# State space gates in chunks one to eight, squares added by GpSimd, and wide final sums

**Profile.** The page is one execution under the profiler, slowest core; times in us unless marked ns, Lnnn a source line. Parts: engine busy times, 40 slices in busy tenths (PEclk is TensorE's granted clock), DMA queues, the critical chain, the costliest instruction groups (busy, mean ns, idle before and its releaser), DMA issues. The chain is left out here.

```text
span 5070.0 us, 83754 instructions
## 1 busy us (share of the span) xinstructions
PE 4601.9 (91%) x28889; PEld 4277.1 (84%) x28889; DVE 3568.5 (70%) x6872; ACT 1803.2 (36%) x3737; POOL 1496.6 (30%) x1358
## 2 busy tenths in 40 slices
PE   7999999688887989997988578999999999999997
PEld 5999999677776659896887567999999999999997
DVE  3101555454554652344899997999999999999996
ACT  3111333232322552223444693333333333333332
POOL 0000000111110000000000004777777777777773
PEclk9999999888888779997999799999999999999997
DMA  4332222223232324433999358999999999999996
GB/s 158 120 134 90 83 88 95 110 98 108 102 110 83 70 60 155 181 131 124 355 335 337 148 198 324 372 363 367 373 366 381 377 370 367 378 374 370 380 377 222
DMA packets 350790, 1170.27 MB, mean 231 GB/s; under 512 B 40128, under 2 KB 91456, under 8 KB 344256
## 3 DMA queue, kind: packets, MB, share of 16 engines
q0 software_dynamic: 147456, 536.94, 28.2%
q1 hardware_dynamic: 160480, 483.07, 26.5%
q10 hardware_dynamic: 42720, 148.52, 7.7%
HBM read 971.20 MB, written 197.46 MB: 231 GB/s over the span
## 5 line engine op out<-in xcount | busy, mean ns | idle before, releaser
L2198 POOL DMA_INDIRECT ex_vr<-in_expert_v,ex_at x512 | 610.9, 1193 | 225.9 <-issue 152.9
L2196 POOL DMA_INDIRECT ex_ur<-scr_u_rows,ex_at x512 | 573.6, 1120 | 296.6 <-issue 118.1
L2385 DVE SCALAR_TENSOR_TENSOR ex_acc_rows<-ex_vr,ex_wt,ex_acc_rows 128x1024 f32<-128x1024 f32 x512 | 648.7, 1277 | 1.0 <-DMA ex_vr<-in_expert_v,ex_at 0.6
L2377 DVE SCALAR_TENSOR_TENSOR ex_ur<-ex_ur,h_rows 128x1024 f32<-128x1024 f32 x512 | 615.3, 1216 | 21.5 <-DMA ex_ur<-scr_u_rows,ex_at 20.6
L2190 POOL COPY ex_at<-picked_at 128x4 uint32 x128 | 103.1, 805 | 1494.8 <-POOLq L125 1494.3
L933 POOL TENSOR_TENSOR sd_cts<-sd_cT,sd_ea 128x512 f32<-128x512 f32 x72 | 92.5, 1284 | 1427.6 <-ACT sd_ea L891 1427.6
L2208 PE MATMUL ex_ps<-hd_hi,ex_u_hi 128*128 128x320 f32 x2048 | 469.3, 310 | 18.2 <-PEq L125 16.4
L2208 PE MATMUL ex_ps<-hd_lo,ex_u_hi 128*128 128x320 f32 x2048 | 469.2, 310 | 0.0
L2208 PE MATMUL ex_ps<-hd_hi,ex_u_lo 128*128 128x320 f32 x2048 | 468.4, 310 | 0.0
L2299 ACT ACTIVATE ex_gel<-ex_dot 128x1 f32<-128x1 f32 x512 | 103.7, 203 | 903.5 <-DVE ex_ur L2377 903.5
L479 DVE TENSOR_TENSOR pr_w_lo<-pr_w,pr_w_hi 128x1024 fp32r<-128x1024 f32 x56 | 68.6, 1225 | 488.0 <-ACT pr_w_hi L475 488.0
(11 more groups left out here) (359 smaller groups left out, 11386.4 us busy)
## 6 DMA issues: line engine op xcount, KB each, us to landing
pk_raw_u<-in_expert_u SPq DMA_DIRECT2D x128, 512.0 KB, 6.5
scr_u_rows<-pk_rows_u ACTq DMA_DIRECT2D x128, 512.0 KB, 6.2
ex_u<-in_expert_u SPq DMA_DIRECT2D x128, 512.0 KB, 6.7
ex_v<-in_expert_v SPq DMA_DIRECT2D x128, 512.0 KB, 8.4
scr_gate<-gt_stage SPq DMA_DIRECT2D x10, 4096.0 KB, 12.6
ex_gate<-scr_gate SPq DMA_DIRECT2D x32, 1280.0 KB, 8.9
pr_w<-in_w_main SPq DMA_DIRECT2D x58, 512.0 KB, 4.6
scr_xbc<-pr_out ACTq DMA_DIRECT2D x32, 576.0 KB, 3.7
```

The lines of the kernel that those rows point to most:

```text
L2196: nc.gpsimd.indirect_dma_start(out=ur[:, s], out_offset=None, in_=scr["u_rows"], in_offset=by).then_inc(ur_in[s], 16)
L2198: nc.gpsimd.indirect_dma_start(out=vr[:, s], out_offset=None, in_=io["expert_v"].rearrange("j i d -> (j i) d"), in_offset=by).then_inc(vr_ ...
L2377: v.scalar_tensor_tensor(out=ur[:, s], in0=ur[:, s], scalar=1.0, in1=rows[:, s], op0=ALU.mult, op1=ALU.mult, accum_out=dot[:, m:m + 1]).th ...
L2385: v.scalar_tensor_tensor(out=acc_g[:, s], in0=vr[:, s], scalar=wt[:, m:m + 1], in1=acc_g[:, s], op0=ALU.mult, op1=ALU.add).then_inc(row_r[ ...
```

**Starting point.**

| what | value |
|---|---|
| median of three runs | 5069.1 us (5064.07 to 5070.1) |
| profiled execution: time, span | 5071.81 us, 5070.0 us |
| busy: TensorE, VectorE, ScalarE, GpSimd | 91%, 70%, 36%, 30% |
| state space part | about 926 to 1632 us of the span |
| granted TensorE clock, 1440 to 1520 us | 0.83 |
| granted TensorE clock, 5020 to 5040 us, in the finish | 0.50 |
| TensorE idle ahead of the last chunk's narrow products (L793), 1360 to 1530 us, two groups | 6.3 us |
| TensorE idle ahead of the cumulative sums (L756), the same stretch | 6.8 us |
| a chunk's four exponentials on ScalarE (L894) | 1.26 us |
| a gate piece's copy out of PSUM (L869) | 0.46 us |
| ScalarE's square of a group (L907) | 2.12 us from 1438.86 us |
| reciprocal of 128x9 on VectorE (L2482), root of 128x9 on ScalarE (L2496) | 0.215 us, 0.27 us |
| from one tile's sums to the next in the finish (L2513) | 23.67, 28.26, 32.84 us past 5000: 4.6 us |
| ScalarE's square of a finish tile, 128x1152 (L2494) | 1.16 us |

**Reference program.**

```python
proj = h @ w_in                      # columns hold, among others, the branch gates
...
y = y * jax.nn.silu(z)               # SSD output, 8 groups of 256 channels
y = y.reshape(b, T, SSM_GROUPS, GROUP_NORM_DIM)
y = y * lax.rsqrt(jnp.mean(y * y, axis=-1, keepdims=True) + EPS)
...
def rmsnorm(x, g):                   # y_prompt, y_sample = rmsnorm(x, final_g)
    xf = x * lax.rsqrt(jnp.mean(x * x, axis=-1, keepdims=True) + EPS)
    return xf * g
```

**Modification.** The gate products go in portions of 9 into chunks one to eight (in chunk eight ahead of its scan), and 9 stay with each sample row. GpSimd adds the two tiles of squares of a group into the first one, and TensorE sums nine 128-column blocks of one tile in place of two. In the finish the sums are taken with ones as the stationary operand over up to 512 columns, so the sums arrive on all partitions; root and reciprocal then act on 128x1152, and the spreading matmuls are gone. `COLS` is 512, 512 and 128 columns; LAST is 8, NT 9, NB 8, F 72.

```diff
@@ -662,7 +662,7 @@
         xdt_r, bk_r, seg_r, ea_r, dec_r, mt_r, cts_r = (sem("sd_" + n, 2) for n in ("xdtr", "bkr", "segr", "ear", "decr", "mtr", "ctsr"))
         y_r, s_r, y_read, h_done = (sem("sd_" + n, 2) for n in ("yr", "sr", "yread", "hdone"))
         xeb_r, sb_r, sb_done = (sem("sd_" + n, 2) for n in ("xebr", "sbr", "sbdone"))
-        sq_r, var_r, root_r, rec_r, spread_r, used_r = (sem("sd_" + n) for n in ("sqr", "varr", "rootr", "recr", "spreadr", "usedr"))
+        sq_r, both_r, var_r, root_r, rec_r, spread_r, used_r = (sem("sd_" + n) for n in ("sqr", "bothr", "varr", "rootr", "recr", "spreadr", "usedr"))
         y_out, y_st, hs_st, hp_st = sem("sd_yout", 2), sem("sd_yst", 2), sem("sd_hsst"), sem("sd_hpst")
         yg_r = sem("sd_yg")
         chain = sem("sd_chain")
@@ -696,8 +696,9 @@
         SPREAD = {3: (0, 2), 4: (2, NV)}
         USED = {3: 0, 4: 1, 5: 2}
         TAKEN = {4: 0, 7: 1}
-        IN_CHUNK = 8
-        IN_CHUNKS = IN_CHUNK * (LAST - 2)
+
+        IN_CHUNK = 9
+        IN_CHUNKS = IN_CHUNK * LAST
         IN_ROWS = (2 * F - IN_CHUNKS) // NB
 
         def over_groups(eng, group):
@@ -811,11 +812,10 @@
 
             def variances(i, s):
 
-                pe.wait_ge(sq_r, i * 2 + s + 1 + START)
+                pe.wait_ge(both_r, i * 2 + s + 1 + START)
                 sample_states_done(pe, i, s)
                 for c in range(NT):
-                    for j in range(2):
-                        last = mm(psR[:, 0, c:c + 1], sq[:, j, c * P:(c + 1) * P], ones[:, 0:1], start=(j == 0), stop=(j == 1))
+                    last = mm(psR[:, 0, c:c + 1], sq[:, 0, c * P:(c + 1) * P], ones[:, 0:1], start=True, stop=True)
                 last.then_inc(var_r, 1)
 
             def spread(i, s, first, end):
@@ -835,8 +835,8 @@
                 for c in range(NT):
                     if c < LAST:
                         prepare(i, s, c + 1)
-                        if 0 < c < LAST - 1:
-                            gates(i, s, (c - 1) * IN_CHUNK, c * IN_CHUNK)
+                    if c > 0:
+                        gates(i, s, (c - 1) * IN_CHUNK, c * IN_CHUNK)
                     scan(i, s, c)
                     if before and c == 0:
                         variances(*before)
@@ -921,6 +921,10 @@
 
         @block.gpsimd
         def _(pool):
+            def add_squares(g):
+                pool.wait_ge(sq_r, g + 1 + START)
+                nc.gpsimd.tensor_tensor(sq[:, 0], sq[:, 0], sq[:, 1], ALU.add).then_inc(both_r, 1)
+
             with pool.Fori(0, G // 2) as i:
                 for s in range(2):
                     for c in range(NT):
@@ -931,6 +935,7 @@
                         if c == 0:
                             pool.wait_ge(x_in[s], i * 64 + 64 + START)
                         nc.gpsimd.tensor_tensor(cts[:, q], cT[:, s, at].unsqueeze(1).to_broadcast([P, R, P]), ea[:, q], ALU.mult).then_inc(cts_r[q], 1)
+                    add_squares(i * 2 + s)
 
         @block.vector
         def _(dve):
@@ -2445,12 +2450,12 @@
         sb, pb, sem = open_(nc, ctx)
         x_rest = sb("fo_x", [P, KD - AHEAD, T])
         x = [x_first[:, k] for k in range(AHEAD)] + [x_rest[:, k] for k in range(KD - AHEAD)]
-        sq, y, rs = sb("fo_sq", [P, 2, T]), sb("fo_y", [P, KD, T]), sb("fo_rs", [P, NT])
+        sq, y, rstd = sb("fo_sq", [P, 2, T]), sb("fo_y", [P, KD, T]), sb("fo_rstd", [P, T])
         late = sb("fo_late", [P, 2, P])
-        vps, rps, pst = pb("fo_sums", [P, 512]), pb("fo_rstd", [P, TB]), pb("fo_pst", [P, 2, ST * P])
+        ps, pst = pb("fo_ps", [P, TB]), pb("fo_pst", [P, 2, ST * P])
         x_r, y_st, y_r = sem("fo_xr"), sem("fo_yst"), sem("fo_yr")
         turned, scaled = sem("fo_turned"), sem("fo_scaled")
-        squared, summed, rooted, rec_r, spread_r = (sem("fo_" + n) for n in ("sq", "sum", "root", "rec", "spread"))
+        squared, summed, rooted, rec_r = (sem("fo_" + n) for n in ("sq", "sum", "root", "rec"))
         block = begin(nc, ctx)
         ident, ones = per["late"][:, L_ID:L_ID + P], per["late"][:, L_ONE:L_ONE + P]
 
@@ -2479,11 +2484,11 @@
                 dve.wait_ge(scaled, k + 1 + START)
                 v.tensor_tensor(x[k][:, SEQ:T], x[k][:, SEQ:T], late[:, b], ALU.add).then_inc(x_r, 1)
             dve.wait_ge(rooted, 1 + START)
-            v.reciprocal(rs[:], rs[:]).then_inc(rec_r, 1)
-            dve.wait_ge(spread_r, 1 + START)
+            v.reciprocal(rstd[:], rstd[:]).then_inc(rec_r, 1)
+            dve.wait_ge(rec_r, 1 + START)
             dve.wait_ge(x_r, KD + START)
             for k in range(KD):
-                v.scalar_tensor_tensor(out=y[:, k], in0=x[k], scalar=fg[:, k:k + 1], in1=rps[:, 0:T], op0=ALU.mult, op1=ALU.mult).then_inc(y_r, 1)
+                v.scalar_tensor_tensor(out=y[:, k], in0=x[k], scalar=fg[:, k:k + 1], in1=rstd[:], op0=ALU.mult, op1=ALU.mult).then_inc(y_r, 1)
 
         @block.scalar
         def _(act):
@@ -2493,7 +2498,7 @@
                 act.wait_ge(x_r, k + 1 + START)
                 nc.scalar.activation(sq[:, k % 2], x[k], ACT.Square).then_inc(squared, 1)
             act.wait_ge(summed, KD + START)
-            nc.scalar.activation(rs[:], vps[:, 0:NT], ACT.Sqrt, bias=per["eps"][:, 0:1], scale=1.0 / D).then_inc(rooted, 1)
+            nc.scalar.activation(rstd[:], ps[:, 0:T], ACT.Sqrt, bias=per["eps"][:, 0:1], scale=1.0 / D).then_inc(rooted, 1)
 
         @block.tensor
         def _(pe):
@@ -2509,15 +2514,9 @@
                 if k + 1 < KD:
                     turn(k + 1)
                 pe.wait_ge(squared, k + 1 + START)
-                for t in range(NT):
-                    last = nc.tensor.matmul(vps[:, t:t + 1], sq[:, k % 2, t * P:(t + 1) * P], ones[:, 0:1],
-                                            start=(k == 0 and t == 0), stop=(k == KD - 1 and t == NT - 1), skip_group_check=True)
+                for a, n in COLS:
+                    last = nc.tensor.matmul(ps[:, a:a + n], ones, sq[:, k % 2, a:a + n], start=(k == 0), stop=(k == KD - 1))
                 last.then_inc(summed, 1)
-
-            pe.wait_ge(rec_r, 1 + START)
-            for t in range(NT):
-                last = nc.tensor.matmul(rps[:, t * P:(t + 1) * P], rs[:, t:t + 1].to_broadcast([P, P]), ident, start=True, stop=True)
-            last.then_inc(spread_r, 1)
 
 
 def build(nc, io, outs):
```

**Predicted.** The prediction took TensorE's narrow sums to bound the start of each state space group. From 5069 us it took 37 for the groups and 7 for the finish, 5025, then allowed for stalls lowering the clock: 5030, between 5008 and 5054.

**After the run.** Slower: a run takes 0.62% more time than it did.

The changed kernel took 5102.3 us (median of four, 5093.76 to 5104.22) against 5068.3 us for the kernel before in the same comparison: ratio 1.0062, 95% interval 1.005 to 1.0074. By the ratio it is slower by 31 us, by the medians by 34; the two profiled executions, which the table compares, lie 21.6 us apart.

What follows compares the result with a forecast made beforehand.

Steps and rivals of the forecast that it cites:

- Gate stalls: Chunks three and six: TensorE waits for ScalarE to take the finished piece, about 2 us each time, 4 a group.
- The forecast's own slower case: Both waits in chunks three and six cost 5 us, half clock behind them and in the finish: 5078 us; slower 0.05.
- The sum for the groups: State space groups: all gains and losses there together, given as 37 us gained.
- Filled holes: Gates in chunks seven and eight fill TensorE's idle before the last chunk, sample rows shrink: about 3.5 us gained a group.
- Halved narrow sums: Start of each group: half as many narrow sums on TensorE cost 3.84 us less, 31 us over eight groups.
- GpSimd's add hides: Start of each group: the added GpSimd work, 2.9 us, fits in GpSimd's idle time, except at the last group.
- A better clock: State space groups: TensorE's clock falls less, worth 1 us a group.
- Finish: After the groups: wide products lift the clock, period 4.6 to about 3.2 us, 11 us less; 7 net after the tail.
- The terms of the tail: End of the finish: spread's 3.72 us saved, wide root about 0.9 and wide reciprocal 7.2 us paid; 4 us go back.

**Why the prediction was wrong.**

The forecast was 5030 us with a range of 5008 to 5054, and faster; it was 5102 and slower by 0.6%. The failing step is the price of the two stalls.

**The cause.** A group has 144 gate products, done in pieces of 24 that all go through one PSUM tile. Portions of 9 make pieces end inside chunks three and six, and ScalarE empties the tile only behind the exponentials of chunks four and seven. TensorE stands in the middle of a portion, with the scan of its own chunk queued behind it: its waiting for this copy went from 3.1 to 72.8 us in all, 63.2 of them in these two chunks. The two stretches grew by 5.2 and 6.1 us a group. With ScalarE's copy moved one chunk earlier and nothing else altered, the changed kernel took 5015.1 us, 1.1% under the kernel before, where as it was it lay 0.6% above; with portions of 8 in the same chunks, 5023.3 us. With the gate portions alone on the kernel before, 75 us were lost. The Trainium skill (PSUM — Partial Sum Buffer, Engine vs sequencer instructions) says that ScalarE's queue is strictly first in, first out and that matmuls keep program order. The trace agrees: neither the copy passed the exponentials nor the scan the waiting product.

**Gate stalls: seen, but sized at 2 us each.** The forecast named the two places and the reason, and put about 2 us on each without adding up what lies between. First, the waits measured are 3.35 and 4.62 us in one group (3.35 and 4.55 in the mean of eight): the whole chain from the next chunk's cumulative sums over VectorE's mask, ScalarE's copy, decay, four exponentials and the piece's copy, less what TensorE still did of its portion. The trace of the kernel before had these durations (0.69 for the mask and 0.82 for two products of VectorE, then 0.27, 0.60, 1.26 and 0.46 us on ScalarE; 4.1 in all without the gaps between them). Second, the clock, for which the forecast allowed 5 us in the whole kernel: after the stall shown above it was 0.50 for 6 us, so that products took 0.52 us for 0.34, and the chunk's scan and spread slowed as well. In the one group where it stayed at 1.00 the stretch of the first stall grew by 3.5 us, in the others by 4.7 to 6.3. Two stalls at 5.6 us, the mean of what the stretches grew, in place of 2 are 58 us over eight groups, of the 72 us between forecast and result. The forecast's own slower case, 5 us a stall, was the right mechanism and nearly the right size; it had a chance of 0.05. Its sum of 5078 us has 64 us for sixteen stalls of 5, which are 80, and with 80 it would be 5094. Part of that nearness is luck, as that case also has the finish 4 us slower, and it came out 9.8 faster.

**The sum for the groups.** The forecast's 37 us gained in the groups does not follow from its terms. The narrow sums (31 us) and the clock (8 us) make 39 if the filled holes pay for the stalls, and 35 if the stalls cost 0.5 us a group more than the holes give.

**Filled holes: right in kind.** For the gate products put where TensorE had idled ahead of the last chunk, and taken out of the sample rows, 3.5 us a group were forecast; the stretch before the last chunk's output and the rows together gave 4.8. With the stalls gone the gates' new places are a gain: 5015.1 us with the copy one chunk earlier, 5037.0 us with the gates where they had been, the other parts of the change kept in both; that is 22 us where 28 were forecast.

**Halved narrow sums: mechanism right, term too large for this kernel.** The norm's sums take half as many matmuls since GpSimd adds the two tiles of squares. Eight times 3.84 us, 31 us, was read from one group, which ran its sums at half clock (7.68 us). Only three of the eight groups of the kernel before took over 7 us; the other five took 4.5 to 5.1. After the change the sums took 2.07 us at full clock and 3.84 to 4.00 at half, and six of eight groups ran them at half. Over all groups they went from 45.9 to 27.3 us, 18.6 less. The stretch that holds them saved 2.2 us a group in the changed kernel and 3.2 in the kernel whose gate products were put back where they had been, where the eight groups took 26.9 us less than before.

**GpSimd's add hides: right.** It was scaled to 2.9 us and measured 2.62; the first product of a group started as far behind the mask add as before. Only at the last group is it in the open: TensorE waited 6.3 us ahead of those sums where it had waited 3.3. The forecast's sum has nothing for these 3 us.

**A better clock, 1 us a group: wrong in sign for the kernel as changed.** The mean granted clock over the groups fell from 0.88 to 0.86. Without the stalls it rose: to 0.91 with the copy taken one chunk earlier.

**Finish: right, and larger.** 7 us were forecast net and 9.8 measured. The period fell to about 2.5 us, not 3.2; the eight tiles gained 14.0 us where 11 were forecast. The terms of the tail were good: root 0.95 us more, reciprocal 7.35 against 7.2 forecast, 4.3 us lost in all where 4 were forecast. The Trainium skill (VectorE: DVE Perf Modes, First, the fixed hardware budget) has the reciprocal as an iterative divide with a repeat count of 8. No run here shows that count; what the trace shows is 6.4 ns an element for the reciprocal against 1.2 for the scaling of equal width (1.42 us for 1152).

**What to carry to other kernels.**

When work is cut into portions that feed one shared PSUM buffer, let buffer boundaries fall on portion boundaries, or place the evacuation right behind the portion that finishes the buffer; here the place of the evacuation alone is worth 1.8% of the kernel, about 90 us (ratios to the kernel before of 1.0062 and 0.9886). A wait put inside an in-order queue costs the chain up to the release, added up term by term, and then the clock that the engine loses by standing: here 3.3 us of wait and another 1.2 to 2.8 for the clock in all but one of the groups, at the first of the two stalls. When a term is multiplied by the number of groups, look at several of them, at either clock, and not at one.

**What the runs showed of the hardware.**

In plain f32, summing 1152 columns with 18 recorded one-column matmuls (nine calls) took 3.84 us at the lower clock in the finish and in the groups, and 2.07 at the higher in the groups; six recorded matmuls of up to 512 columns took 4.00 and 2.10 us. Wide and narrow forms cost nearly the same TensorE time at one clock.

What differed with the wide form was the clock: 0.50 in the finish before, 1.00 after the change from 5050 us on, behind the first tile's sums, although TensorE was recorded busy all the time in both (20.00 of 20 us in the row below, of the kernel before, and 14.00 of 14 from 5050 to 5064 us of the changed kernel):

```profile
core 0: us, PE busy (x) PEld busy (x) DVE busy (x) ACT busy (x) POOL busy (x), PEclk, DMA share, GB/s
5020.00:5040.00 20.00, 20.00 (x97) 20.00 (x98) 8.37 (x19) 5.82 (x5) 0.00 (x0) 0.50 0.13 51
```

It did so each time: over the finish's sums the mean clock was 0.50 in both kernels with the narrow form and 0.87 to 0.93 in the four with the wide one. Why the narrow form leaves the clock low is not shown.
